# Projections of a two-layer trunk: float32 operands multiplied directly, five places for weight blocks, the output product begun by halves

## The chip, the cores and the metric

One Trainium2 chip, all 8 cores, one program. Every core holds the whole model and computes 32 of the 256 tokens to the end; nothing is exchanged between cores. The metric is the time of the slowest core in microseconds (us). Four cores make a die (0 to 3, 4 to 7).

## The reference

Two layers over x (256 tokens x 1024, float32), each a mixer followed by an expert layer:

```
h = rmsnorm(x, norm_mix[l])
layer 0: proj = h @ w_in (3080 columns: q, k, v of two kinds of attention, and gates)
         x = x + concat(out_a, out_b) @ w_out          # forgetting + differential attention
layer 1: proj = h @ w_in (1536 columns: 16 query heads, 4 key/value heads)
         x = x + sliding_window_attention(...) @ w_out
h = rmsnorm(x, norm_ffn[l])
q = h @ w_q; per head two lists of 128 scores, top 16 of each, top 16 of the 256 sums
x = x + sum over 8 heads x 16 picks of softmax * gelu(u[e] . h) * v[e]    # u, v: 16384 x 1024
```

At the end one more rmsnorm. All is float32.

## The kernel before

**Tokens.** Layer 0's mixer takes queries of 128 tokens (`tt` = 0) and keys and values of all 256 (`tt` = 0, 1). Layer 0's experts take 128 tokens; layer 1 has 32 own tokens.

**Weights.** The matrices are cut into 21 blocks of 1024 rows x 512 columns (`BLOCK`, 2 MB each): six of layer 0's input (QD, KD, VD for differential, QF, KF, VF for forgetting attention), two of its output, four of its query matrix `pq`, then three, two and four of layer 1. SyncE (SP) loads them in the order of `LOAD_ORDER` into three places of `ring` (n mod 3). A load waits until the last product with the block that was in the place (`BEFORE`, `LAST_USE`). The last `pq` block of a layer goes to `ring_behind`, which lies on one of the two places of `w_hi`.

**The split product.** A block's product with 128 tokens goes over 8 chunks `c` of 128 rows. TensorE (PE) multiplies not the float32 words but `fp32r` parts: ScalarE (ACT) copies each quarter of a block into `w_hi` (`split_hi`, line 586), VectorE (DVE) takes three quarters of the rest `w_lo` in place (`split_lo`, L884) and GpSimd (POOL) one (L536). The normed tokens `h_t` are split likewise into `h_hi` and `h_lo` (L876), and so is the mixer's output into `mix_hi`, `mix_lo`. `split_product` then issues three matmuls per chunk, 512 columns wide: high by high (L1213), low tokens by high weights (L1220), and high tokens by low weights (L1228); in the output product, where the tokens come late, the last two change places (L1216, L1225).

**Order.** `FIRST` is the order written out by hand of layer 0's mixer, walked through by PE, ACT and DVE alike. PE's items are `in` (a whole product), `begin` (its chunks 0 to 3, the rest follow at `in`), `f` (gates, plain float32 matmuls, L1267), `T` (transposes), and `step` k (the logits of head pair k, the transposed probabilities of pair k-2 (L1319) and the product with the values of pair k-3 (L1332)). In an `in` item block QD and QF have 128 tokens, the other four 256, so there are 10 products of 8 chunks. The items at the end were: step 7, step 8, `begin out` 0, step 9, `begin out` 1, step 10, `mixT` 0, `mixT` 1. `begin out` opened the sum of an output half with one matmul by the identity (L1260); `mixT` turns the mixer's output. `mixT` 0 waits for `mix_ready`, which DVE gives at the end of its step 7, after an inverse root of 11 short instructions and four multiplications (L983).

**After it.** PE turns x, forms the queries head by head (`queries`, L1356: 16 float32 matmuls for one head) and the scores (L1370); DVE picks the experts. POOL fetches each pick (1 MB for 128 tokens) by an indirect DMA into one of 7 slots (L548), when pick i-7 has been added; DVE takes the dot product (L1049), ACT the gate and a diagonal matrix (L720), and PE adds the pick by two matmuls of 128x512 float32 (`add_picks`, L1381). Layer 0 has 128 picks, layer 1 has 32. Layer 1's input blocks are loaded when pick 124 of layer 0 is added.

Of the kernel before, what the change touches and what calls it, by code (L numbers as in the profile page):

```python
# [20 lines left out]
F32R = mybir.dt.float32r  # L21
# [6 lines left out]
P = 128  # L28
# [35 lines left out]
RING = 3  # L64
SBUF_ALIGN = 32

SPLIT = [at for at in BLOCK if at[0] != "pq"]
SPLITS = {at: m for m, at in enumerate(SPLIT)}
HI_RING = 2
QUARTERS = 4  # L70
DVE_QUARTERS = 3
POOL_QUARTER = [0 if at[:2] == ("in", 1) else QUARTERS - 1 for at in SPLIT]


PLACE = [n % RING for n in range(len(BLOCK))]
for _l in range(2):
    PLACE[BLOCK["pq", _l, 3]] = RING + SPLITS["out", _l, 0] % HI_RING

BEFORE = [max([m for m in range(n) if PLACE[m] == PLACE[n]], default=None) for n in range(len(BLOCK))]
for _l in range(2):  # L80
    BEFORE[BLOCK["pq", _l, 3]] = BLOCK["out", _l, 0]
LOADS = [PLACE[:n + 1].count(PLACE[n]) for n in range(len(BLOCK))]
LOAD_ORDER = list(BLOCK.values())
for _l in range(2):
    _n = BLOCK["pq", _l, 3]
    LOAD_ORDER.remove(_n)
    LOAD_ORDER.insert(LOAD_ORDER.index(BLOCK["pq", _l, 2]), _n)

HALVED = [BLOCK["in", l, 0] for l in range(2)]

H_SPLIT = [(0, tt, half) for tt in range(2) for half in range(2)] + [(2, 0, half) for half in range(2)]
# [36 lines left out]
def split(m, *quarters):  # L128
    return [("split", m, q) for q in quarters or range(QUARTERS)]


FIRST = split(0) + [("root",)] + split(1) + [("in", QD, 0)] + split(2) + [("in", KD, 0), ("in", KD, 1)] + split(3)
FIRST += [("f",), ("in", VD, 0), ("in", VD, 1), ("cum",), ("T", QD, 0), ("T", KD, 0), ("T", KD, 1)] + split(4)
FIRST += [("in", QF, 0), ("step", 0)] + split(5, 0) + [("begin", KF, 0), ("step", 1)] + split(5, 1)
FIRST += [("in", KF, 0), ("step", 2), ("T", QF, 0), ("T", KF, 0)] + split(5, 2) + [("begin", KF, 1), ("step", 3)] + split(5, 3)
FIRST += [("in", KF, 1), ("begin", VF, 0), ("T", KF, 1), ("step", 4)] + split(6, 0, 1) + [("in", VF, 0), ("step", 5)]
FIRST += split(6, 2) + [("begin", VF, 1), ("step", 6)] + split(6, 3) + [("in", VF, 1), ("step", 7), ("step", 8)] + split(7, 0)
FIRST += [("begin out", 0), ("step", 9), ("begin out", 1), ("step", 10), ("mixT", 0), ("mixT", 1)] + split(7, 1, 2, 3)
# [114 lines left out]
def trunk(nc, x, consts, masks, scan, gains, w_f, w, keys_t, uv0, uv1, out):  # L253
    uv = [uv0, uv1]
    with ExitStack() as ctx:
# [6 lines left out]
        def split_part(name, shape, of, at=0):  # L262

            return nc.alloc_sbuf_tensor_at(name, shape, F32R, offset=places[of] + 4 * at)

# [7 lines left out]
        w_hi = sb("w_hi", [P, HI_RING, C * COLS], F32R)  # L273
# [74 lines left out]
        mixed_at = SLOTS * 2 * D - 2 * D  # L348
# [20 lines left out]

        ring_behind = nc.alloc_sbuf_tensor_at("ring_behind", [P, HI_RING, C * COLS], F32, offset=places["w_hi"])  # L370
        w_lo = split_part("w_lo", [P, RING, C * COLS], "ring")
        h_hi = [split_part(f"h_hi{tt}", [P, C, P], "keys", tt * D) for tt in range(TT)]
        h_lo = [split_part(f"h_lo{tt}", [P, C, P], of) for tt, of in enumerate(("h_rows", "diag"))]
        mix_hi, mix_lo = split_part("mix_hi", [P, C, P], "diag"), split_part("mix_lo", [P, C, P], "h_rows")
        h_hi1, h_lo1 = split_part("h_hi1", [P, C, P], "diag"), split_part("h_lo1", [P, C, P], "h_rows")
        mix_hi1, mix_lo1 = (split_part(name, [P, C, P], "slots", at) for name, at in (("mix_hi1", mixed_at), ("mix_lo1", mixed_at + D)))

# [13 lines left out]
        w_full = [sem(f"w_full{s}") for s in range(RING + HI_RING)]  # L391
# [26 lines left out]
        mix_hi_ready = sem("mix_hi_ready")  # L418
        mix_lo_ready = sem("mix_lo_ready")
        w_hi_ready = sem("w_hi_ready")  # L420
        w_lo_ready = sem("w_lo_ready")
        w_lo_ready_pool = sem("w_lo_ready_pool")
        h_hi_ready = sem("h_hi_ready")
        h_lo_ready = sem("h_lo_ready")
# [15 lines left out]
        def block_place(n):  # L440
            place = PLACE[n]
            return ring[:, place, :] if place < RING else ring_behind[:, place - RING, :]

        def rows_of_w(n):
            return block_place(n).rearrange("p (c n) -> p c n", c=C)

        def quarter_of(m, q):

            n, cols = PLACE[BLOCK[SPLIT[m]]], slice(q * C * COLS // QUARTERS, (q + 1) * C * COLS // QUARTERS)
            return ring[:, n, cols], w_lo[:, n, cols], w_hi[:, m % HI_RING, cols]  # L450

        def split_rows(k, tt, half):

            cs = slice(4 * half, 4 * half + 4)
            hi, lo = (h_hi1, h_lo1) if k else (h_hi[tt], h_lo[tt])
            return h_t[:, cs, tt * P:(tt + 1) * P], hi[:, cs, :], lo[:, cs, :]
# [27 lines left out]
        def _(sp):  # L484
# [8 lines left out]
            def load_block(n):  # L493
                if BEFORE[n] is not None:
                    sp.wait_ge(mm_done, LAST_USE[BEFORE[n]] + 1)
                half = C * COLS // 2 if n in HALVED else 0
                if half:
                    sp.dma_start(block_place(n)[:, 0:half], w[n][:, 0:half]).then_inc(w_half, 16)
                sp.dma_start(block_place(n)[:, half:], w[n][:, half:]).then_inc(w_full[PLACE[n]], 16)
# [8 lines left out]
            for n in LOAD_ORDER[RING:LATE_BLOCK]:  # L508
                load_block(n)
                if n == BLOCK["pq", 0, 0]:  # L510

                    assert LAST_USE[BEFORE[n]] == J["in", VF, 1]
                    sp.dma_start(keys[:], keys_t[0]).then_inc(keys_in, 16)
            sp.wait_ge(pick_used, PICKS[0] - SLOTS + 3)
            for n in LOAD_ORDER[LATE_BLOCK:]:
# [47 lines left out]
        @block.scalar
        def _(act):
# [35 lines left out]

            def split_hi(m, q):
                n = BLOCK[SPLIT[m]]
                if q == 0 and n in HALVED:
                    act.wait_ge(w_half, 16 * (HALVED.index(n) + 1))
                elif q == (QUARTERS // 2 if n in HALVED else 0):
                    act.wait_ge(w_full[PLACE[n]], 16 * LOADS[n])
                if q == 0:
                    if m >= HI_RING:

                        act.wait_ge(mm_done, LAST_USE[BLOCK[SPLIT[m - HI_RING]]] + 1)  # L610
                raw, lo, hi = quarter_of(m, q)
# [129 lines left out]
            for at in H_SPLIT[0:2 * TT]:  # L741
                rows_hi(*at)
            for item in FIRST:
                if item[0] == "split":
                    split_hi(*item[1:])
                elif item[0] == "in":
# [9 lines left out]
                elif item == ("mixT", 1):  # L756
                    act.wait_ge(mix_turned, 1)
                    copy(mix_hi[:, 4:C, :], ps_tr[:, 0, :].rearrange("p (c t) -> p c t", c=4)).then_inc(mix_hi_ready, 1)
                elif item[0] == "mixT":
                    copy(mix_hi[:, 0:4, :], bank_of("mixT", 0).rearrange("p (c t) -> p c t", c=4)).then_inc(mm_out, 1)  # L760
                elif item[0] == "step":
                    attention_step(item[1])
# [3 lines left out]
            def split_some(at, *quarters):  # L766
                for q in quarters:
                    split_hi(SPLITS[at], q)

            split_some(("in", 1, 0), 0, 1)  # L770
            for at in H_SPLIT[2 * TT:]:
                rows_hi(*at)
            split_some(("in", 1, 0), 2, 3)
            all_squares(2, x_rows_new(0))
            split_some(("in", 1, 1), *range(QUARTERS))
            at = RSTD[2, 0]
            for half in range(2):
# [3 lines left out]
                if half == 0:  # L781
# [734 lines left out]
```

## Time and profile before

| | |
|---|---|
| median of 3 runs | 754.76 us (751.42 to 756.19) |
| profiled execution | 755.15 us; span of its slowest core (6) 753.3 us |
| spans of the cores | 741.5 to 753.3 us |
| mean granted clock of TensorE | 0.872 to 0.915 |
| busy: PE, DVE, ACT, POOL | 569.0, 409.0, 277.5, 204.1 us |
| bytes | 218.71 MB at 290 GB/s |
| chain that ended last | DMA 38%, PE 33%, DVE 13%, issue 10%, ACT 5% |

The profile is one execution on core 6. A busy share is a mean over stages with different limits, so the stages are read one by one. "Idle before, releaser" names what an engine waited for. The granted clock is a share of 2.4 GHz.

### The profile page before, as it was taken

How to read it: one execution, taken by the hardware profiler on the slowest of the kernel's cores; microseconds unless marked ns; L12 is line 12 of the kernel's file. 1: busy time of each engine (PE TensorE's matmuls, PEld its weight loads, DVE VectorE, ACT ScalarE, POOL GpSimd, SP SyncE). 2: the span in 40 equal slices, each digit the busy share in tenths (PEclk: the TensorE clock that was granted, in tenths of full speed). 3: DMA queues.
4: the chain of work that ended last, by engine and by line, in shares of the span. 5: the costliest groups of instructions: out<-in, count | busy, mean ns of one | idle time of the engine just before them, and what ended most of it. 6: DMA issues, size and time to landing. Idle time of an engine off the chain costs nothing.

```text
span 753.3 us, 6324 instructions; the slowest of 8 cores (741.5 to 753.3 us)
## 1 busy us (share of the span) xinstructions
PE 569.0 (76%) x1933; PEld 311.6 (41%) x1933; DVE 409.0 (54%) x987; ACT 277.5 (37%) x735; POOL 204.1 (27%) x182
## 2 busy tenths in 40 slices
PE   4899999999849657486486574866657898988875
PEld 3788777995313222132132221322213578551110
DVE  5675343753373473654735636434337748786444
ACT  5556442233242332242423332422226741243222
POOL 1311111122415324233143242333303132234310
PEclk9888888887979979989799799899997989887887
DMA  9945334899899999999999999999995869999993
GB/s 262 346 149 195 112 90 150 268 297 315 267 338 336 335 327 331 341 331 336 344 328 335 341 336 341 318 343 339 337 344 211 296 214 307 318 309 328 342 343 117
DMA packets 28017, 218.71 MB, mean 290 GB/s; under 512 B 3120, under 2 KB 3248, under 8 KB 4304
## 3 DMA queue, kind: packets, MB, share of 16 engines
q0 software_dynamic: 23040, 167.78, 66.5%
q1 hardware_dynamic: 4944, 50.53, 20.7%
q8 instruction: 15, 0.25, 0.1%
q14 instruction: 18, 0.15, 0.1%
HBM read 218.17 MB, written 0.13 MB: 290 GB/s over the span
## 4 chain that ended last, share of the span: by engine, by line
DMA 38%; PE 33%; DVE 13%; issue 10%; ACT 5%; POOL 1%; SPq 0%; POOLq 0%; ACTq 0%; DVEq 0%
DMA slots<-uv,route 35%; PE ps_lg L1381 13%; PE ps_mm L1356 5%; PE ps_mm L1213 3%; PE ps_mm L1220 3%; PE ps_mm L1228 3%; DMA ring<-w 2%; DVE w_lo L884 2%; ACT L716 1%; PE ps_lg L1305 1%; ACT diag L720 1%; POOL w_lo L536 1%; ACT gates L717 1%; DVE route L1028 1%; DVE route L1025 1%
## 5 line engine op out<-in xcount | busy, mean ns | idle before, releaser
L1381 PE MATMUL ps_lg<-slots,diag 128*128 128x512 f32 (+1 forms) x640 | 332.6, 663 | 150.9 <-ACT diag L720 149.5
L1049 DVE SCALAR_TENSOR_TENSOR product<-slots,h_rows 128x1024 bf16<-128x1024 f32 x160 | 194.1, 1224 | 240.8 <-DMA slots<-uv,route 240.7
L548 POOL DMA_INDIRECT slots<-uv,route x160 | 163.7, 1023 | 369.4 <-PE ps_lg L1381 300.1
L1381 PEld LDWEIGHTS ps_lg<-slots,diag 128*128 128x128 f32 (+1 forms) x640 | 112.1, 188 | 366.4 <-ACT diag L720 237.3
L716 ACT ACTIVATE gates<-dots 128x1 f32<-128x1 f32 x160 | 31.9, 200 | 252.0 <-DVE product L1049 251.8
L536 POOL TENSOR_TENSOR w_lo<-ring,w_hi 128x1024 fp32r<-128x1024 f32 x13 | 35.2, 2710 | 125.8 <-ACT w_hi L586 125.8
L720 ACT ACTIVATE diag<-cf,gates 128x128 f32<-128x128 f32 (+1 forms) x160 | 61.6, 385 | 5.2
L884 DVE TENSOR_TENSOR w_lo<-ring,w_hi 128x1024 fp32r<-128x1024 f32 x39 | 51.5, 1365 | 18.5 <-ACT w_hi L586 18.5
L586 ACT ACTIVATE w_hi<-ring 128x1024 fp32r<-128x1024 f32 x52 | 51.8, 1049 | 14.2 <-DMA ring<-w 14.2
L1213 PE MATMUL ps_mm<-w_hi,h_hi 128*128 128x512 f32 (+2 forms) x104 | 46.4, 449 | 6.5 <-ACT w_hi L586 4.8
L717 ACT ACTIVATE gates<-gates,route 128x1 f32<-128x1 f32 x160 | 47.1, 294 | 5.2
L1356 PE MATMUL ps_mm<-h_t,ring 128*128 128x128 f32 x384 | 48.9, 292 | 0.0
L1356 PEld LDWEIGHTS ps_mm<-h_t,ring 128*128 128x128 f32 x384 | 47.8, 207 | 0.4 <-issue 0.4
L1220 PE MATMUL ps_mm<-w_hi,h_lo 128*128 128x512 f32 (+2 forms) x104 | 45.0, 436 | 2.0 <-DVE h_lo L876 2.0
L1228 PE MATMUL ps_mm<-w_lo,h_hi 128*128 128x512 f32 (+2 forms) x104 | 28.1, 406 | 0.9 <-DVE w_lo L884 0.7
L1213 PEld LDWEIGHTS ps_mm<-w_hi,h_hi 128*128 128x128 f32 (+1 forms) x104 | 21.5, 207 | 13.8 <-issue 6.8
L1220 PEld LDWEIGHTS ps_mm<-w_hi,h_lo 128*128 128x128 f32 (+1 forms) x104 | 21.6, 208 | 8.4 <-DVE h_lo L876 2.3
L716 ACT ACT_TABLE_LOAD x10 | 12.8, 1283 | 29.3 <-DVE product L1049 29.3
L869 DVE TENSOR_TENSOR h_t<-ps_lg,cf 128x512 f32<-128x512 f32 x10 | 6.9, 691 | 29.5 <-PE ps_lg L1186 29.3
L1228 PEld LDWEIGHTS ps_mm<-w_lo,h_hi 128*128 128x128 f32 (+1 forms) x104 | 19.4, 192 | 6.8 <-DVE w_lo L884 1.6
L586 ACT ACTIVATE h_t<-ps_mm 128x256 f32<-128x256 f32 (+1 forms) x12 | 3.9, 326 | 41.3 <-PE ps_mm L1356 36.4
L1356 PEld LDWEIGHTS ps_mm<-h_t,ring_behind 128*128 128x128 f32 x128 | 17.4, 223 | 1.6 <-issue 1.6
(176 smaller groups left out, 486.2 us busy)
## 6 DMA issues: line engine op xcount, KB each, us to landing
ring<-w SPq DMA_DIRECT2D x17, 2048.0 KB, 10.3
ring<-w SPq DMA_DIRECT2D x4, 1024.0 KB, 11.6
ring_behind<-w SPq DMA_DIRECT2D x2, 2048.0 KB, 16.8
slots<-uv,route POOLq DMA_INDIRECT x160, 16.4
keys<-keys_t SPq DMA_DIRECT2D x2, 1024.0 KB, 12.9
gain<-gains SPq DMA_DIRECT2D x3, 512.0 KB, 16.2
route<-masks SPq DMA_DIRECT2D x1, 640.0 KB, 20.4
xo<-x SPq DMA_DIRECT2D x1, 512.0 KB, 5.8
```

The source lines that it names most:

```text
L548: pool.indirect_dma_start(out=slots[:, s * 2 * D:(s + 1) * 2 * D], out_offset=None, in_=uv[l], in_offset=bass.IndirectOffsetOnAxis(ap=idx[ ...
L586: return act.activation(dst, src, ACT.Copy, scale=scale)
L716: link(act.activation(gates[:, k:k + 1], dots[:, k:k + 1], ACT.Gelu_apprx_tanh))
L717: link(act.activation(gates[:, k:k + 1], gates[:, k:k + 1], ACT.Copy, scale=weight[:, k:k + 1]))
L720: act.activation(diag[:, i % DIAGS, 0:width], spread, ACT.Copy, scale=gates[:, k:k + 1]).then_inc(diag_ready, 1)
L884: dve.tensor_tensor(lo, raw, hi.bitcast(F32), ALU.subtract).then_inc(w_lo_ready, 1)
L1049: dve.scalar_tensor_tensor(out=product[:, k % 2, :], in0=slot(i)[0], scalar=1.0, in1=h_rows[:], op0=ALU.mult, op1=ALU.mult, accum_out=dots ...
L1213: pe.matmul(bank, rows_hi[:, c], hi[:, c], start=(c == 0 and not begun), stop=False)
L1220: pe.matmul(bank, rows_lo[:, c], hi[:, c], start=False, stop=False)
L1228: ins = pe.matmul(bank, rows_hi[:, c], lo[:, c], start=False, stop=(c == C - 1))
L1356: ins = pe.matmul(bank[:, b * P:(b + 1) * P], w[:, c, at:at + P], h_t[:, c, 0:P], start=(c == 0), stop=(c == C - 1))
L1381: ins = pe.matmul(ps_lg[0:width, half, :], diag[:, i % DIAGS, 0:width], slot(i)[1][:, half * COLS:(half + 1) * COLS], start=(k == 0), stop ...
```

## The change

The parts are gone: `w_hi`, `w_lo`, `h_hi`, `h_lo`, `mix_hi`, `mix_lo`, their semaphores, and every instruction that made them (`split_hi`, `rows_hi` on ACT, `split_lo`, `rows_lo`, `mix_rest` on DVE, `split_lo` on POOL). One matmul per chunk multiplies `h_t` by the block as it was loaded. `ring` has five places, all blocks are loaded in their order, and `ring_behind` is gone. The keys are loaded behind the last output block. `mixT` 0 comes right behind step 7, and `begin out` now also multiplies chunks 0 to 3 of its half.

```diff
-RING = 3
+RING = 5
...
 PLACE = [n % RING for n in range(len(BLOCK))]
...
+BEFORE = [n - RING if n >= RING else None for n in range(len(BLOCK))]
+LOADS = [n // RING + 1 for n in range(len(BLOCK))]
...
-FIRST += split(6, 2) + [("begin", VF, 1), ("step", 6)] + split(6, 3) + [("in", VF, 1), ("step", 7), ("step", 8)] + split(7, 0)
-FIRST += [("begin out", 0), ("step", 9), ("begin out", 1), ("step", 10), ("mixT", 0), ("mixT", 1)] + split(7, 1, 2, 3)
...
+FIRST += [("T", KF, 1), ("step", 4), ("in", VF, 0), ("step", 5), ("begin", VF, 1), ("step", 6), ("in", VF, 1), ("step", 7)]
+FIRST += [("mixT", 0), ("step", 8), ("begin out", 0), ("step", 9), ("begin out", 1), ("step", 10), ("mixT", 1)]
...
-            for n in LOAD_ORDER[RING:LATE_BLOCK]:
+            for n in range(3, LATE_BLOCK):
                 load_block(n)
-                if n == BLOCK["pq", 0, 0]:
...
+                if n == BLOCK["out", 0, 1]:
                     sp.dma_start(keys[:], keys_t[0]).then_inc(keys_in, 16)
...
-                copy(hi, raw).then_inc(w_hi_ready, 1)
...
-                dve.tensor_tensor(lo, raw, hi.bitcast(F32), ALU.subtract).then_inc(w_lo_ready, 1)
...
-                for c in chunks:
-                    pe.wait_ge(w_hi_ready, m * QUARTERS + c * QUARTERS // C + 1)
-                    pe.matmul(bank, rows_hi[:, c], hi[:, c], start=(c == 0 and not begun), stop=False)
...
-                        pe.matmul(bank, rows_lo[:, c], hi[:, c], start=False, stop=False)
...
-                        ins = pe.matmul(bank, rows_hi[:, c], lo[:, c], start=False, stop=(c == C - 1))
...
+            def product(bank, rows, at, chunks=range(C), cols=slice(0, COLS), begun=False):
+
+                n = BLOCK[at]
+                w = rows_of_w(n)[:, :, cols]
                 for c in chunks:
+                    if n in HALVED and c == 0:
+                        pe.wait_ge(w_half, 16 * (HALVED.index(n) + 1))
+                    elif c == (C // 2 if n in HALVED else chunks[0]):
+                        pe.wait_ge(w_full[PLACE[n]], 16 * LOADS[n])
+                    ins = pe.matmul(bank, rows[:, c], w[:, c], start=(c == 0 and not begun), stop=(c == C - 1))
                 return ins
...
             def project(b, tt, bank, chunks):
-                pe.wait_ge(h_hi_ready, 2 * tt + 2)
...
+                pe.wait_ge(h_t_ready, TURN[0, tt, 1] + 1)
+                return product(bank, h_t[:, :, tt * P:(tt + 1) * P], ("in", 0, b), chunks)
...
                 pe.matmul(begun["out", half], ident, xo[:, half * COLS:(half + 1) * COLS], start=True, stop=False)
+                pe.wait_ge(mm_out, J["mixT", 0] + 1)
+                product(begun["out", half], mix_t, ("out", 0, half), range(C // 2), begun=True)
...
-                split_product(begun["out", half], (mix_hi, mix_lo), ("out", 0, half), begun=True, rest_of_rows=(mix_lo_ready, 2), rows_late=True)\
...
+                product(begun["out", half], mix_t, ("out", 0, half), range(C // 2, C), begun=True).then_inc(mm_done, 1)
...
-                split_product(outs[half], (mix_hi1, mix_lo1), ("out", 1, half), begun=True, rest_of_rows=(mix_lo_ready, 3), rows_late=True).then_inc(mm_done, 1)
+                product(outs[half], mix_t1, ("out", 1, half), begun=True).then_inc(mm_done, 1)
```

## Rows read from the trace of the kernel before

**Rows 1.** Stretches of core 6: busy time of each engine, granted clock, DMA.

```profile
13.50:132.20 118.70, 113.92 (x490) 93.00 (x491) 62.09 (x128) 59.30 (x108) 21.64 (x8) 0.83 0.55 181
132.20:196.10 63.90, 61.30 (x333) 48.12 (x332) 34.70 (x107) 19.37 (x59) 14.59 (x15) 0.80 0.90 283
196.10:568.20 372.10, 238.29 (x475) 89.27 (x474) 188.40 (x447) 122.27 (x377) 115.97 (x113) 0.91 0.99 335
570.60:620.20 49.60, 41.68 (x197) 28.48 (x197) 34.57 (x48) 29.72 (x49) 16.76 (x9) 0.86 0.68 228
635.20:741.60 106.40, 89.71 (x298) 34.91 (x297) 64.56 (x184) 33.61 (x111) 33.14 (x32) 0.83 0.97 324
```

**Rows 2.** Chain of waits, 0 to 60 and 130 to 200: start, us, what.

```profile
3.44 18.45 DMA ring<-w
...
24.28 0.43 PE ps_mm L1220
...
28.61 1.81 PE ps_mm L1228 x8
...
35.86 4.22 PE ps_mm L1267 x32
...
44.29 2.10 PE ps_mm L1228 x8
...
168.57 8.40 PE ps_lg L1381 x16
```

**Rows 3.** TensorE by line and shape: count, busy us and mean ns, idle.

```profile
L1381 PE MATMUL ps_lg<-slots,diag 128*128 128x512 f32 x512 | 260.6, 651 | 135.2 <-ACT diag L720 133.8 <-issue 1.4
L1213 PE MATMUL ps_mm<-w_hi,h_hi 128*128 128x512 f32 x80 | 36.9, 461 | 5.0 <-ACT w_hi L586 4.8 <-ACT route L586 0.2
```

**Rows 4.** TensorE's float32 matmuls of 512 columns in order of time.

```profile
184.01 16.57 PE L1381 MATMUL ps_lg<-slots,diag 128*128 128x512 f32 x31 [1.42 <-ACT diag L720]
...
500.08 1.98 PE L1381 MATMUL ps_lg<-slots,diag 128*128 128x512 f32 x4 [1.13 <-ACT diag L720]
```

**Rows 5.** Tile slots: duration of L1381, min/median/max ns.

```profile
L1381 PE MATMUL ps_lg<-slots,diag x640: 592/592/1222, 168.4 to 745.4; 128*128 128x512 f32 x128, 128*32 128x512 f32 x32
```

**Rows 6.** Timeline of the start: transfers' issue and the first uses.

```profile
5.46 0.60 SPq L499 DMA_DIRECT2D ring<-w  x1
...
15.08 2.01 ACT L586 ACTIVATE w_hi<-ring 128x1024 fp32r<-128x1024 f32 x2 [0.66 <-DMA ring<-w]
...
31.52 3.90 ACT L586 ACTIVATE w_hi<-ring 128x1024 fp32r<-128x1024 f32 x4 [5.14 <-DMA ring<-w]
```

**Rows 7.** Timeline from step 7 to the end of layer 0's output product.

```profile
109.70 0.70 PE L1319 MATMUL ps_tr<-cf,slots 128*128 128x128 f32 x4
...
112.36 1.14 DVE L983 SCALAR_TENSOR_TENSOR gain<-gain,rstd,route 128x128 f32<-128x128 f32 x4
...
118.00 0.60 ACT L586 ACTIVATE mix_hi<-ps_mm 128x512 fp32r<-128x512 f32 x1 [3.56 <-PE ps_mm L1186]
...
131.99 0.70 PE L1186 MATMUL ps_lg<-cf,xo 128*128 128x128 f32 x4
```

**Rows 8.** Stretches with a lower granted clock.

```profile
185.00:190.00 5.00, 5.00 (x9) 2.11 (x8) 2.46 (x4) 3.14 (x12) 0.94 (x1) 0.66 0.48 157
...
608.00:613.00 5.00, 5.00 (x17) 3.94 (x17) 2.38 (x3) 1.10 (x2) 3.47 (x1) 0.73 0.37 154
```

**Rows 9.** GpSimd's fetches of picks: the eighth, the first that waits for a slot.

```profile
170.94 1.23 POOL L548 DMA_INDIRECT slots<-uv,route  x1 [14.09 <-PE ps_lg L1381]
```

**Rows 10.** Timeline of layer 1's mixer.

```profile
570.50 1.52 DVE L869 TENSOR_TENSOR h_t<-ps_lg,cf 128x512 f32<-128x512 f32 x2
...
593.93 1.26 PE L1186 MATMUL ps_mm<-cf,slots 32*128 32x32 f32 x12
...
606.32 0.79 PE L1213 MATMUL ps_tr<-w_hi,mix_hi 128*128 128x512 f32 x1 [1.11 <-ACT mix_hi L586]
...
619.40 0.60 PE L1186 MATMUL ps_lg<-cf,xo 128*128 128x128 f32 x4
```

More of the change, by code:

```diff
@@ L125 @@
 LEAD = 2
[L128 to L136, printed above, removed]
[L137 to L138 removed]
+FIRST = [("root",), ("in", QD, 0), ("in", KD, 0), ("in", KD, 1), ("f",), ("in", VD, 0), ("in", VD, 1), ("cum",)]
+FIRST += [("T", QD, 0), ("T", KD, 0), ("T", KD, 1), ("in", QF, 0), ("step", 0), ("begin", KF, 0), ("step", 1), ("in", KF, 0)]
+FIRST += [("step", 2), ("T", QF, 0), ("T", KF, 0), ("begin", KF, 1), ("step", 3), ("in", KF, 1), ("begin", VF, 0)]
+FIRST += [("T", KF, 1), ("step", 4), ("in", VF, 0), ("step", 5), ("begin", VF, 1), ("step", 6), ("in", VF, 1), ("step", 7)]
+FIRST += [("mixT", 0), ("step", 8), ("begin out", 0), ("step", 9), ("begin out", 1), ("step", 10), ("mixT", 1)]
 PART_ENDS = [[4, PICKS[0]], [4, 6, 10, PICKS[1]]]
@@ L347, in trunk @@
         den1, rden1 = part(KV_HEADS), part(KV_HEADS)
-        mixed_at = SLOTS * 2 * D - 2 * D
+        mix_t1 = part(C, P)
         part = pool_of(route, 6400)
@@ L367, in trunk @@
         ps_pv = psum("ps_pv", [P, 512])
[L370 to L376, printed above, removed]
+        mix_t = diag
         ident = cf[:, CF["ident"]]
@@ L438, in trunk @@
         act_step = sem("act_step")
-        def block_place(n):
-            place = PLACE[n]
-            return ring[:, place, :] if place < RING else ring_behind[:, place - RING, :]
         def rows_of_w(n):
[L445 to L456, printed above, removed]
+            return ring[:, PLACE[n], :].rearrange("p (c n) -> p c n", c=C)
         def mixed_copies(bank):
@@ L740, in _ @@
                     squares(src[:, half * COLS:(half + 1) * COLS], tt and 2 * DEPTH + 1, half)
-            for at in H_SPLIT[0:2 * TT]:
-                rows_hi(*at)
             for item in FIRST:
-                if item[0] == "split":
-                    split_hi(*item[1:])
-                elif item[0] == "in":
+                if item[0] == "in":
                     take_rows(*item[1:])
@@ L786, in _ @@
             ins.then_inc(mm_out, 1)
-            split_some(("out", 1, 0), 0)
             act.wait_ge(zeroed, 2)
@@ L1086, in _ @@
                     turned_out(0, tt, half)
-            for at in H_SPLIT[0:2 * TT]:
-                rows_lo(*at)
             for item in FIRST:
-                if item[0] == "split":
-                    split_lo(*item[1:])
-                elif item == ("root",):
+                if item == ("root",):
                     row_root(0)
@@ L1393, in _ @@
                 {"in": in_rows, "begin": begin_rows, "f": gates, "cum": cumulated, "T": turn_rows, "step": attention_step,
-                 "mixT": mix_turn, "begin out": begin_out, "split": lambda m, q: None, "root": lambda: None}[item[0]](*item[1:])
-            pe.wait_ge(mm_out, J["mixT", 0] + 1)
-            pe.wait_ge(mix_hi_ready, 1)
+                 "mixT": mix_turn, "begin out": begin_out, "root": lambda: None}[item[0]](*item[1:])
+            pe.wait_ge(mix_t_ready, 1)
             for half in range(2):
-                split_product(begun["out", half], (mix_hi, mix_lo), ("out", 0, half), begun=True, rest_of_rows=(mix_lo_ready, 2), rows_late=True)\
-                    .then_inc(mm_done, 1)
+                product(begun["out", half], mix_t, ("out", 0, half), range(C // 2, C), begun=True).then_inc(mm_done, 1)
             turn_out(0)
@@ L1407, in _ @@
                 turn_x(2, 0, half, xo)
-            pe.wait_ge(h_hi_ready, len(H_SPLIT))
+            pe.wait_ge(h_t_ready, TURN[2, 0, 1] + 1)
             for half in range(2):
-                rows = [part[:, :, 0:OWN] for part in (h_hi1, h_lo1)]
-                split_product(bank_of("q", half)[0:OWN, :], rows, ("in", 1, half), rest_of_rows=(h_lo_ready, len(H_SPLIT)))\
-                    .then_inc(mm_done, 1)
+                product(bank_of("q", half)[0:OWN, :], h_t[:, :, 0:OWN], ("in", 1, half)).then_inc(mm_done, 1)
             kv_banks = [bank_of(name)[:, 0:COLS // 2] for name in ("k", "v")]
             def keys_or_values(half, chunks):
-                return split_product(kv_banks[half], (h_hi1, h_lo1), ("in", 1, 2), chunks,
-                                     slice(half * COLS // 2, (half + 1) * COLS // 2))
+                return product(kv_banks[half], h_t[:, :, 0:P], ("in", 1, 2), chunks,
+                               slice(half * COLS // 2, (half + 1) * COLS // 2))
             keys_or_values(0, range(C)).then_inc(mm_done, 1)
```

146 lines of the change are left out of this document (8 added, 138 removed).

## The prediction

> **What bounds the kernel now.** I read the stretches first, then the chain of waits, then TensorE (PE) by line and shape. Up to 132.2 us PE is busy for 113.9 of 118.7 us at a clock of 0.83, up to 196.1 for 61.3 of 63.9, and the DMA share is 0.55 in the first of these [rows 1]. So layer 0's mixer and its routing are bound by PE. From 196.1 to 568.2 the DMA share is 0.99 at 335 GB/s, and from 635.2 to 741.6 it is 0.97 [rows 1]: there the fetches of picks bind, and PE's work is beside them. They can't begin early: from the eighth on each waits for PE to have added a pick [rows 9], so what PE loses before its first add moves the whole fetching stage. Layer 1's mixer is a chain of PE, ACT and DVE.
>
> The price of one chunk is the heart. A line of float32 matmuls shows twice the instructions that the code has: 128 picks x 2 halves are 256 matmuls, and layer 0's form of L1381 has 512 [rows 3]. The fp32r line shows one each: 10 products x 8 chunks, 80 [rows 3]. The pace of an fp32r one is 1.81/8 = 0.226 us at the full clock and 2.10/8 = 0.262 us at 0.81 [rows 2]. A float32 instruction of 512 columns takes 8.40/16 = 0.525 us in the burst at 168.57, in the stretch whose clock is 0.80 [rows 2, 1]. That is two fp32r ones. So a float32 matmul, two such instructions, costs 1.05 us at 0.81, and the three fp32r ones it replaces 0.787. At the full clock four take 1.98 us with a last one of 0.592, so (1.98 - 0.592)/3 = 0.463 each [rows 4, 5]: 0.925 per matmul against 0.679. **The direct product is a third dearer on PE: 0.262 us a chunk at 0.81, 0.246 at full clock.** What the change gives back is waits for parts, and ACT, DVE and POOL time, which were not the bound.
>
> **Part by part.**
>
> Start. QD's first product no longer waits for copies. The block's second half is there by about 15.1, the next block at 21.9 (3.44 + 18.45) [rows 6, 2]; two halves of 1 MB are 3.4 us apart if 2 MB take 6.8, so I take the first at 11.7. Eight chunks from there, the first five microseconds at half the clock (the low pace is 0.43 for one fp32r [rows 2], so 1.72 a chunk, 2.9 chunks; the other 5.1 at 0.925), end near 21.4, still ahead of the 21.9 at which KD's block lands. KD then starts at 22.0 without its split, and 16 chunks x 0.925 end at 36.8; before, the gates began at 35.86 [rows 2]. **+0.9.** Hidden in this: a cold stretch that KD had before, and which goes because PE no longer idles ahead of it.
>
> VD, QF, KF, VF: 16 + 8 + 16 + 16 = 56 chunks x 0.262 = **+14.7**. From 40.1 to step 7 PE hardly idles, so no wait is there to be saved. The splits on ACT, DVE and POOL go at nothing; they were covered by this same PE work.
>
> Layer 0's output product. Before, from the end of step 7 (109.7) to the last of the sum (132.2, under the turn of x) took 22.5 us [rows 7]. After, `mixT` 0 stands right behind step 7, but DVE is ready only at 112.36 + 1.14 = 113.5 [rows 7], so PE stands for 3.8 us, where before it did step 8 and the first `begin out`. Queued behind that stall is everything on PE. The sum: stall 3.8; `mixT` 0 0.54; step 8's 4 transposes and 8 value matmuls 0.53 + 1.05; first half of an output 1.05 + 4 x 1.05 = 5.25 (the identity matmul is float32 too, 2 x 0.525); step 9 1.6; second 5.25; step 10 1.05; DVE's copy and `mixT` 1 0.9; ACT's copy 0.6 [rows 7] and its wake 0.1; 8 chunks 8.4. Together 29.1: **+6.6**. Only 8 x 0.525 = 4.2 of it is the dearer matmul; the rest is the moved wait, less the small idle that the early chunks fill. Ends of this term: +2.8 if DVE were done in time, +6.6.
>
> Clock after that stall. PE's wait of 1.42 us before 184.01 was followed by 5 us at 0.66 [rows 4, 8]. The same after 3.8 us: (0.81 - 0.66)/0.81 of some 5 to 7 us, **+1.3** (ends 0 and 1.7).
>
> Loads. Blocks 3 and 4 go out at once instead of behind the products of blocks 0 and 1; the stretch's DMA share is 0.55, and PE is the bound, so earlier blocks give nothing. The keys and `pq` blocks come earlier too. Routing: the same float32 matmuls at the same clock, 0.
>
> Layer 1's mixer. Before, DVE's splits set it up to 593.93, when the queries are turned [rows 10]. After, PE does: h_t is ready at 572.0; 16 query chunks and, at half the width, 8 for k and 4 for v make 22 x 0.925 = 20.4, plus 2.2 for about 4.3 us at the low clock: 594.6, **+0.6**. The middle is a chain of ACT and DVE without a split on it, 0. The output product took 606.32 to 619.40 = 13.1 us, the first 4.4 at the low clock (of the stretch from 608, 5 x 0.27 / 0.5 = 2.7 us are at half clock [rows 10, 8]). After: 16 x 0.925 + 2.1 = 16.9, **+3.8**.
>
> DMA relief in layer 1. From 635.2 to 741.6 the queues moved 106.4 x 324 = 34.5 MB [rows 1]; 32 picks are 33.6. The other 0.9 MB were `pq` blocks, which now load before: at most 2.8 us, at least 0 where the picks are paced by their indices. I take **-2**.
>
> Sum: 0.9 + 14.7 + 6.6 + 1.3 + 0.6 + 3.8 - 2 = **+25.9**. The profiled execution has 755.15 us (2 more than its span), so 781.0. It stands 0.4 above the median of the runs, which changes nothing here: 781.
>
> **Rivals.**
>
> A. The clock comes free (ends as no change). The granted 0.81 is a limit of this load: 0.262 us for an fp32r matmul from 44 us on, 0.80 in the routing [rows 2, 1]. If ACT, DVE and POOL fall silent and it is lifted, everything on PE there runs at 1.0: between 40.1 and 132.2, 72 chunks cost 66.6 instead of 56.7, the other 35.4 us shrink to 28.8, the moved wait adds 3.8, so +7.1; routing from 132.2 to 184 gains 9.7; with the start and layer 1 the sum is +0.4, some 755.6. Against it: the routing is plain float32, with the splits silent, and has 0.80 [rows 1]. By that row I give it 4%. The Trainium skill ("TensorE: Matmul & The Clock Gate", Part 1) has a limit of 13/16 on a die with three cores busy, driven by current and so by the data; by it the denser PE work here could meet the limit no later than now, and the trace's 0.81 in both kinds of matmul agrees.
>
> B. The early loads hurt. Five blocks are now outstanding at the start. If they share the queues instead of following one another, KD's block comes late by up to the time of one more block (31.5 - 21.9 = 9.6 us [rows 6, 2]), and PE stands: 791. Against it: the third block, out at 5.46, landed at 31.5, when the second had been there for 9.6 us [rows 6]; they came in turn. 6%. The Trainium skill ("DMA: Bandwidth & Descriptors", Queues, rings and completion order) has descriptors of one ring taken in ring order, which speaks against it too.
>
> C. The loss is partly absorbed: stall, cold stretch and layer 1 cost nothing, only 0.9 + 14.7 + 2.8 stay, and relief is whole, -2.8: +15.6, 770.8. 7%; for it speaks that attention steps now have longer products between them, so that their results are always there.
>
> **The numbers.** Forecast 781, 82%; A 4%, B 6%, C 7%; 1% for a gain that I can't name. Range: low is the sum without the stall and its cold stretch (-5.1), with whole relief (-0.8), a warmer layer 1 (-2), and the runs' own spread (-3.3): 769.5. High: the limit of 0.81 met earlier in KD's product (up to +2), no relief (+2), spread (+1.4), and part of B: 788. Within 1% (747.2 to 762.3), about what a measurement can't tell from no change: A and a tail of C, 5%. Faster: the unnamed gain and a tail of A, 2%. Slower: the rest, 93%.
>
> **What would show it.** The products as 288 instructions of one new line (128 matmuls of 512 columns and 16 of 256, x2), 0.525 us apart at 0.81. Gates beginning near 36.8; the eighth fetch near 194.5 instead of 170.94; a wait of PE for DVE's L983 line of about 3.8 us ahead of `mixT` 0; the stage from first add to the last of layer 0 as long as before, 0.99 DMA; layer 1's output product 16.9 us. Wrong would make it: a float32 matmul of these shapes at another pace than L1381's, a clock above 0.81 before 190 us, or a fetching stage that shortens when it starts later.

## The result

The changed kernel is slower: 780.84 us (median of 10 runs, 776.36 to 788.95) against 754.51 (10 runs), a ratio of 1.0354 with an interval of 1.0314 to 1.0394. The profiled execution took 779.91 us, 24.8 more than that of before. The ratio goes by the executions in which neither die (four cores) lags the other at a lower clock; of the changed kernel's thirteen these are three, with 779.91, 780.80 and 781.80 us. The page of the profile after, slowest core 5: busy time of each engine, and the chain that ended last.

```profile
span 778.0 us, 5905 instructions; the slowest of 8 cores (757.3 to 778.0 us)
PE 583.8 (75%) x1789; PEld 283.3 (36%) x1789; DVE 344.5 (44%) x939; ACT 225.2 (29%) x677; POOL 172.4 (22%) x169
DMA 36%; PE 31%; issue 17%; DVE 10%; ACT 4%; POOL 1%; SPq 0%; POOLq 0%; ACTq 0%; DVEq 0%
```

DVE lost 64 us of work, ACT 52 and POOL 32, and PE, with 144 instructions fewer, has 15 us more. The products by shape (line 1042, as in [rows 3]):

```profile
L1042 PE MATMUL ps_mm<-ring,h_t 128*128 128x512 f32 x160 | 83.7, 683 | 2.2 <-DMA ring<-w 2.0 <-ACT route L511 0.2
L1042 PE MATMUL ps_mm<-ring,diag 128*128 128x512 f32 x32 | 17.4, 703 | 0.7 <-ACT diag L511 0.7
```

160 instructions are the 80 chunks, two each. Their price is in the chain of waits after, which answers to [rows 2, 7] (start, us, what):

```profile
3.28 18.47 DMA ring<-w
...
21.88 14.10 PE ps_mm L1042 x32
35.99 4.26 PE ps_mm L1083 x32
40.25 16.81 PE ps_mm L1042 x32
...
58.11 0.54 PE ps_mm L1024 x4
...
123.61 1.02 PE ps_pv L1148 x8
...
127.10 1.15 DVE gain L843 x4
...
128.29 0.87 PE ps_mm L1024 x4
129.17 0.85 PE ps_tr L1135 x4
130.02 1.60 PE ps_pv L1148 x8
131.62 1.36 PE ps_mm L1074 x2
132.98 4.20 PE ps_mm L1042 x8
...
146.85 8.71 PE ps_mm L1042 x16
```

VD's 32 instructions take 16.81 us, 0.525 each at the clock of 0.81; KD's take 14.10, 0.441 at full clock. KD's block lands at 21.75 (3.28 + 18.47), as before (21.89). Between 123.61 + 1.02 = 124.63 and 128.29 PE waits 3.65 us for DVE's four multiplications (`gain` L843), and the four small groups behind it take 4.7 us where the prediction's sum has 3.2: a stretch at a lower clock, which I call cold.

Where the time lies, by core: the first fetch of a pick, from there to the end of layer 0's picks (POOL's memset), from there to layer 1's first fetch, the rest, and the span. Means over eight cores; the rows of the second and the third chip are of the experiments below.

| us | first fetch | picks, layer 0 | mixer, layer 1 | rest | span |
|---|---|---|---|---|---|
| before | 147.1 | 420.5 | 64.0 | 116.6 | 748.3 |
| after | 169.0 | 418.0 | 66.3 | 116.0 | 769.3 |
| slowest core before, 6 | 148.2 | 422.4 | 64.5 | 118.1 | 753.3 |
| slowest core after, 5 | 171.6 | 423.4 | 65.5 | 117.6 | 778.0 |
| second chip: before | 137.2 | 414.9 | 63.9 | 116.2 | 732.1 |
| second chip: after (after_again) | 156.9 | 414.9 | 66.1 | 116.5 | 754.3 |
| fourth_pass | 155.0 | 416.9 | 70.8 | 115.7 | 758.4 |
| old_order | 152.5 | 414.1 | 64.5 | 115.0 | 746.1 |
| ring3 | 154.2 | 417.0 | 64.4 | 117.3 | 752.9 |
| half_chunks | 116.2 | 414.7 | 49.2 | 116.1 | 696.2 |
| l1_direct | 137.6 | 415.1 | 61.2 | 116.5 | 730.5 |
| mixed | 138.7 | 414.9 | 61.7 | 116.3 | 731.7 |
| third chip: after (after_third) | 156.8 | 415.4 | 65.7 | 116.2 | 754.1 |
| old_order_2 | 152.6 | 414.1 | 65.6 | 115.4 | 747.7 |
| late_mix | 153.5 | 413.6 | 65.3 | 115.4 | 747.8 |
| l1_direct_2 | 137.7 | 414.3 | 61.5 | 115.3 | 728.8 |

The loss is ahead of the first fetch, and the picks' stage only hands it on.

On two cores most of it is missing. Stretches of core 2 and core 5 of the changed kernel, 60 to 110 us (columns as [rows 1]):

```profile
60.00:110.00 50.00, 48.28 (x179) 28.62 (x177) 13.12 (x44) 18.19 (x56) 0.00 (x0) 1.00 0.46 160
```

```profile
60.00:110.00 50.00, 49.31 (x137) 26.64 (x138) 11.20 (x36) 14.12 (x39) 0.00 (x0) 0.81 0.35 136
```

Core 2 had the full clock, issued 179 matmuls where core 5 issued 137, and first fetched at 152.20 (146.18 before); core 3 likewise at 152.53. The other six fetched first at 171.6 to 176.6. In layer 1's mixer it is the other way round: it takes 73.3 and 72.9 us on cores 2 and 3, at 0.81 and less, and 62.4 to 65.5 on the six, so its mean of 66.3 is no level of any core. The slowest core is the metric, so the two don't help.

The clock also moved on the six. Core 5 before and after, 40 to 60 us:

```profile
40.00:60.00 20.00, 17.97 (x85) 14.43 (x84) 14.70 (x29) 14.44 (x22) 4.12 (x2) 1.00 0.52 171
```

```profile
40.00:60.00 20.00, 19.77 (x51) 9.58 (x50) 3.25 (x13) 5.78 (x12) 0.00 (x0) 0.81 0.93 312
```

Before, the clock first fell to 0.81 at 61 us on cores 0 to 3, at 65 on 4 and 5 and at 36 on 6 and 7; after, at 19 us on cores 0, 1, 6 and 7, at 35 on 4 and 5, and on 2 and 3 not before 508. Between 18 and 125 us the six cores were at 0.81 for 100 us in the mean where they had been for 71 before. By my estimate from these rows (29 us more, each with 0.19 of it lost) 5.5 us of the loss on the six cores is this and not the added work. Each is one execution, and whether the change brought the fall forward is not shown.

### The profile page after: what moved, and what is told of

Same layout as the page of the kernel before. It is cut to its first block, busy times and chain, and to the rows that moved or that the text cites. A ratio compares the mean times of both kernels' runs of the same rounds, so it can differ in the third digit from the quotient of the medians.

```text
span 778.0 us, 5905 instructions; the slowest of 8 cores (757.3 to 778.0 us)
## 1 busy us (share of the span) xinstructions
PE 583.8 (75%) x1789; PEld 283.3 (36%) x1789; DVE 344.5 (44%) x939; ACT 225.2 (29%) x677; POOL 172.4 (22%) x169
## 3 DMA queue, kind: packets, MB, share of 16 engines
q1 hardware_dynamic: 4944, 50.53, 18.9%
## 4 chain that ended last, share of the span: by engine, by line
DMA 36%; PE 31%; issue 17%; DVE 10%; ACT 4%; POOL 1%; SPq 0%; POOLq 0%; ACTq 0%; DVEq 0%
DMA slots<-uv,route 34%; PE ps_mm L1042 12%; PE ps_lg L1197 10%; PE ps_mm L1172 5%; DMA ring<-w 2%; PE ps_lg L1121 1%; ACT L623 1%; ACT diag L627 1%; PE ps_pv L1148 1%; DVE route L885 1%; DVE route L888 1%; POOL slots L478 1%; DVE route L889 1%; ACT gates L624 1%; DVE route L856 1%
## 5 line engine op out<-in xcount | busy, mean ns | idle before, releaser
L1197 PE MATMUL ps_lg<-slots,diag 128*128 128x512 f32 (+1 forms) x640 | 320.2, 640 | 164.3 <-ACT diag L627 164.1
L623 ACT ACTIVATE gates<-dots 128x1 f32<-128x1 f32 x160 | 31.9, 200 | 253.9 <-DVE product L909 253.7
L1042 PE MATMUL ps_mm<-ring,h_t 128*128 128x512 f32 (+2 forms) x208 | 101.3, 646 | 3.0 <-DMA ring<-w 2.0
L1172 PE MATMUL ps_mm<-h_t,ring 128*128 128x128 f32 x512 | 66.2, 294 | 1.4 <-issue 1.4
L1172 PEld LDWEIGHTS ps_mm<-h_t,ring 128*128 128x128 f32 x512 | 64.7, 209 | 4.2 <-issue 4.2
L1042 PEld LDWEIGHTS ps_mm<-ring,h_t 128*128 128x128 f32 (+1 forms) x208 | 40.4, 199 | 56.0 <-issue 52.2
L511 ACT ACTIVATE slots<-ps_mm,rstd 128x512 f32<-128x512 f32 (+2 forms) x14 | 9.1, 655 | 72.6 <-PE ps_mm L1042 72.6
L623 ACT ACT_TABLE_LOAD x10 | 12.8, 1283 | 29.4 <-DVE product L909 29.4
L1042 PE MATMUL ps_mm<-ring,diag 128*128 128x512 f32 x32 | 17.4, 703 | 0.7 <-ACT diag L511 0.7
L1042 PE MATMUL ps_tr<-ring,slots 128*128 128x512 f32 x32 | 17.0, 698 | 1.1 <-ACT slots L511 1.1
L563 ACT ACTIVATE slots<-ps_lg,neg_max 128x256 f32<-128x256 f32 x16 | 7.4, 469 | 25.0 <-DVE neg_max L814 25.0
L909 DVE DVE_READ_ACCUMULATOR product<-slots,h_rows 128x1 f32 x160 | 13.1, 82 | 0.0
## 6 DMA issues: line engine op xcount, KB each, us to landing
slots<-uv,route POOLq DMA_INDIRECT x160, 16.8
```

Of the source, the lines that this page charges most:

```text
L511: return act.activation(dst, src, ACT.Copy, scale=scale)
L623: link(act.activation(gates[:, k:k + 1], dots[:, k:k + 1], ACT.Gelu_apprx_tanh))
L909: dve.scalar_tensor_tensor(out=product[:, k % 2, :], in0=slot(i)[0], scalar=1.0, in1=h_rows[:], op0=ALU.mult, op1=ALU.mult, accum_out=dots ...
L1042: ins = pe.matmul(bank, rows[:, c], w[:, c], start=(c == 0 and not begun), stop=(c == C - 1))
L1172: ins = pe.matmul(bank[:, b * P:(b + 1) * P], w[:, c, at:at + P], h_t[:, c, 0:P], start=(c == 0), stop=(c == C - 1))
L1197: ins = pe.matmul(ps_lg[0:width, half, :], diag[:, i % DIAGS, 0:width], slot(i)[1][:, half * COLS:(half + 1) * COLS], start=(k == 0), stop ...
```

## The experiments

They ran on two other chips than the first comparison, and there the kernel before takes 738.7 to 740.7 us. So each is set against the runs of before and of the changed kernel on its own chip.

**The changed kernel again** (no edit).

> The changed kernel once more, as the measure for the others on the same chip. Both theories: 780.8 us within 3, first fetch of a pick at 171 to 176 us on the cores whose clock is 0.81, and at about 152 on a core whose clock stays at 1.0.

760.29 us against 740.73, ratio 1.0249 (1.0209 to 1.0289). The clock is 0.97 to 1.0 from 60 to 110 us on every core, and the first fetch is at 156.9. The absolute time missed: the clock was higher. The loss is 19.6 us here and 26.3 on the first chip. But 0.81 isn't absent here: between 18 and 125 us the cores were at it for 21 us in the mean, against 6 in before_again.

**The kernel before again** (no edit).

> The kernel before, for its trace beside the others. In the last batch the changed kernel and its variants ran at a clock of mostly 1.0 between 40 and 200 us, where the first profiles had 0.81. Theory (the limit of 0.81 belongs to the chip and the moment, not to the kernel): this one too has 1.0 there if the others of this batch do, its first fetch at about 138 to 142 us instead of 148. Rival (float32 work draws less than split work and so runs at a higher clock): it has 0.81 and a first fetch at 148.

Its clock from 60 to 110 us on core 1 is 0.98:

```profile
60.00:110.00 50.00, 47.88 (x248) 38.73 (x247) 25.21 (x66) 27.55 (x67) 7.51 (x3) 0.98 0.38 137
```

The other cores have 0.95 to 1.00. So the split kernel, with ACT, DVE and POOL at work, runs at nearly the full clock there too: the level differs by the chip or the moment. That float32 work is granted more than split work is not borne out.

**The fourth pass.**

> The kernel before, with a fourth fp32r product in every chunk, low tokens by low weights: PE has the four passes of the direct product, and everything else (splits on ACT, DVE and POOL, three places, order) is that of before. My theory (the count of passes on PE is the loss): layer 0's mixer +72 x 0.262 = 18.9 us, layer 1's output product +16 x 0.226 = 3.6, layer 1's queries 0 to 1, together 22.5 to 23.5, so 777 to 778. Rival (the loss comes from the loads, the places or the removed splits): within 3 us of the kernel before, 755 to 758.

```diff
...
                     else:
                         weights_lo(c)
-                        ins = pe.matmul(bank, rows_hi[:, c], lo[:, c], start=False, stop=(c == C - 1))
+                        pe.matmul(bank, rows_hi[:, c], lo[:, c], start=False, stop=False)
+                    ins = pe.matmul(bank, rows_lo[:, c], lo[:, c], start=False, stop=(c == C - 1))
```

764.56 us, ratio 1.0316 (1.0269 to 1.0364), 23.8 us slower than before. The new line 1229 stands in the trace beside the old ones (PE by line and shape):

```profile
L1213 PE MATMUL ps_mm<-w_hi,h_hi 128*128 128x512 f32 x80 | 34.2, 428 | 2.9 <-ACT w_hi L586 2.5 <-ACT route L586 0.4
L1228 PE MATMUL ps_mm<-w_lo,h_hi 128*128 128x512 f32 x80 | 31.9, 398 | 0.0
L1229 PE MATMUL ps_mm<-w_lo,h_lo 128*128 128x512 f32 x80 | 31.9, 398 | 0.0
```

PE has no idle time ahead of it; it comes on top. With the splits, the three places and the old order all kept, adding the one fp32r pass makes the kernel as slow as the change does, and 4 us more. The first query moves from 123.1 to 141.0 (mean of the cores), 17.9 us; 72 passes at 0.226 are 16.3, and between 18 and 125 us the cores were at 0.81 for 14.5 us instead of 6.0, which is some 1.6 more by estimate. So the passes are enough for the loss of the mixer of layer 0; what the change gives back lies mainly in layer 1's mixer, 66.1 against 70.8. There the fourth pass cost 6.9, more than the 3.6 to 4.6 that I expected; why is open.

**Half of the chunks.** This kernel leaves out the odd chunks of every sum, so its output is wrong; only its time is of use.

> The changed kernel with only the even chunks of each product, so half the sum is left out and TensorE has two passes' worth of time per chunk instead of four. Theory (these matmuls are on the path one for one in VD to the output product and in layer 1): VD on starts 7 us earlier, then 28 and 8 chunks fewer at 0.88 to 1.05, and 8 + 11 fewer in layer 1, at most -57; what attention's own chain then costs is unknown, so 35 to 55 us faster than the changed kernel. Rival (the loss is not in these passes, or the loads bind at once): less than 20 us faster.

```diff
-                for c in chunks:
+                for c in list(chunks)[::2]:
...
-                    ins = pe.matmul(bank, rows[:, c], w[:, c], start=(c == 0 and not begun), stop=(c == C - 1))
+                    ins = pe.matmul(bank, rows[:, c], w[:, c], start=(c == 0 and not begun), stop=(c == C - 2))
```

702.81 us (702.13 to 709.43), some 57 below the changed kernel on the same chip: the first fetch 40.6 earlier, layer 1's mixer 16.8 shorter, the other two stages as they were. That is at the end of what one for one allows (57), above the 35 to 55 that I named: the matmuls are on the path down to half their number. Between 18 and 125 us the cores were at 0.81 for 13.6 us less, some 2.6 of the 57 by estimate.

**The old order.**

> The changed kernel with the order of before at the end of layer 0's mixer: mixT 0 behind step 10, and all 8 chunks of both output halves behind it. My theory (the moved wait costs by itself): in the changed kernel's trace the stretch from the end of step 7 to the end of the output product has 30.9 us against 22.5 before, 4.2 of the difference being the dearer matmuls; so 4.2 us come back, 776.6, the stretch has 26.7 us and no wait for the line of DVE's multiplications of 3.7 us. Rival (the early chunks fill PE's waits and pay for the stall): slower by up to 1 us, 781 to 782.

```diff
-FIRST += [("mixT", 0), ("step", 8), ("begin out", 0), ("step", 9), ("begin out", 1), ("step", 10), ("mixT", 1)]
+FIRST += [("step", 8), ("begin out", 0), ("step", 9), ("begin out", 1), ("step", 10), ("mixT", 0), ("mixT", 1)]
...
-                pe.wait_ge(mm_out, J["mixT", 0] + 1)
-                product(begun["out", half], mix_t, ("out", 0, half), range(C // 2), begun=True)
```

756.91 us, ratio 1.0211 (1.0153 to 1.0269). Chain of waits on its slowest core:

```profile
112.88 0.44 PE ps_tr L1133 x4
113.31 0.85 PE ps_pv L1146 x8
...
121.15 0.46 PE ps_mm L1024 x4
121.63 0.61 ACT diag L511
122.24 0.69 issue
122.93 14.38 PE ps_mm L1042 x32
```

The output product is in one piece, and PE's longest wait between step 7 and it is 0.81 us; from the first matmul of `mixT` 0 to the first query it takes 17.9 us (mean), against 14.4 before. The difference, 3.5, is 16 chunks by one fp32r pass more. The repetition, with the changed kernel beside it:

> old_order once more, since its ratio was loose (1.015 to 1.027). Theory: 3.5 to 5 us or 0.5 to 0.6% faster than the changed kernel. Rival: the same within 0.2%.

757.61 us, ratio 1.0247 (1.0223 to 1.0271).

> The changed kernel, as the measure for late_mix and old_order_2 on this chip. Ratio to the kernel before 1.025 if the clock is near 1.0 between 40 and 155 us, 1.035 if it is 0.81 there.

759.75 us, ratio 1.0273 (1.0250 to 1.0297), nearer to the first of the two. The times of the two orders differ by 2.1 and in the first batch by 3.4 us, with intervals that overlap; the first fetch comes 4.2 and 4.4 us earlier in the two (152.6 against 156.8, 152.5 against 156.9). By the trace the moved wait costs what was expected; by the time alone the theory isn't separated from the rival.

**`mixT` 0 behind step 9.**

> The changed kernel with mixT 0 behind step 9 instead of step 7, then both early output halves, step 10 and mixT 1: the early chunks stay, the wait is covered by two steps. Theory (the early chunks are worth nothing but the stall that they brought): the stretch from the first matmul of mixT 0 to the first query was 25.5 us (mean of the cores) in the changed kernel and 17.9 in old_order, whose mixT 0 starts 2.7 later, so old_order is about 4.5 us ahead; this one lies 3 to 5 us ahead of the changed kernel, within 1 of old_order. Rival (the early chunks fill waits of the last steps): 1 to 2 us ahead of old_order.

```diff
-FIRST += [("mixT", 0), ("step", 8), ("begin out", 0), ("step", 9), ("begin out", 1), ("step", 10), ("mixT", 1)]
+FIRST += [("step", 8), ("step", 9), ("mixT", 0), ("begin out", 0), ("begin out", 1), ("step", 10), ("mixT", 1)]
```

755.76 us, ratio 1.0230 (1.0204 to 1.0257), 4.0 us ahead of the changed kernel, as the theory has it. Against old_order_2 it is 1.9 us ahead by the time, which the rival said, with intervals that overlap, and 0.9 behind by the first fetch (153.5 against 152.6). So the place of `mixT` 0 cost some 4 us; what the early chunks are worth is within 2 us and stays open.

**Three places.**

> The changed kernel with three places for blocks instead of five. My theory (loads are early enough with either, PE is the bound): 781 within 2 in layer 0's mixer; after it the pq blocks load behind the output product and beside the first fetches, as before, which may cost layer 1 up to 3 us: 781 to 784. Rival 1 (five outstanding loads hurt the start): faster, 776 or less. Rival 2 (the five places are what keeps the loss small): 790 or more.

```diff
-RING = 5
+RING = 3
```

759.60 us, ratio 1.0240 (1.0193 to 1.0287), 0.7 below the changed kernel, the same within the intervals. Neither rival: the number of places is worth nothing that the times show. The 781 of the expectation missed, as in after_again, by the clock.

**Layer 1's input direct.**

> The kernel before, with layer 1's input product alone direct: its three blocks aren't split, one float32 matmul per chunk. In the changed kernel's trace the stretch from h_t to the turn of the queries takes 19.3 us, against 21.9 before, where VectorE's splits set it. Theory (there the split is on the path, so the direct product pays even with four passes): 2.6 us faster than before, 0.3%. Rival (the chain behind it absorbs it, or PE's extra pass eats it): the same within 0.5.

```diff
-SPLIT = [at for at in BLOCK if at[0] != "pq"]
+SPLIT = [at for at in BLOCK if at[0] != "pq" and not (at[:2] == ("in", 1))]
...
-                split_product(bank_of("q", half)[0:OWN, :], rows, ("in", 1, half), rest_of_rows=(h_lo_ready, len(H_SPLIT)))\
-                    .then_inc(mm_done, 1)
+                product(bank_of("q", half)[0:OWN, :], h_t[:, :, 0:OWN], ("in", 1, half)).then_inc(mm_done, 1)
```

737.00 us against 738.73 (12 and 22 runs), ratio 0.9969 (0.9945 to 0.9992): 1.7 us or 0.3% faster than the kernel before, and so than both. Layer 1's mixer is 61.2 us against 63.9. The timeline of PE on its slowest core has the product and the turn of the queries behind it with no wait:

```profile
559.47 14.54 PE L1237 MATMUL ps_mm<-ring,h_t 128*32 128x512 f32 x41
573.85 1.89 PE L1237 MATMUL ps_lg<-ring,h_t 128*128 128x256 f32 x8
575.67 1.27 PE L1171 MATMUL ps_mm<-cf,slots 32*128 32x32 f32 x12
```

In the kernel before, on the same chip, DVE stood there in the chain of waits with two blocks of splits:

```profile
559.44 5.60 DVE w_lo L884 x3
567.27 9.13 DVE w_lo L884 x6
```

> l1_direct once more, perhaps on another chip. Theory: ratio 0.997 to the kernel before, since its gain lies in layer 1's input products (mean of the cores 61.2 against 63.9 us between the end of layer 0's picks and layer 1's first fetch), where the clock was near 1.0 on both chips. Rival (a gain of that chip's states alone): 1.000.

737.68 us against 739.63, ratio 0.9976 (0.9953 to 0.9998), layer 1's mixer 61.5. Both intervals end just below 1, so the gain is small but stands in both; it is 1.7 and 2.0 us of time for 2.4 to 2.7 of the stage.

**QD direct as well.**

> As l1_direct, and block QD too is multiplied directly (TensorE waits for KD's block there anyway), all else split as before. Theory: 2.6 us from layer 1 and 1.6 us from a KD product that starts without a cold stretch, together 4.2 us or 0.55% faster than before, and so faster than both kernels. Rival (the loads of blocks bind at the start, so that QD's product gives nothing): as l1_direct.

```diff
-FIRST = split(0) + [("root",)] + split(1) + [("in", QD, 0)] + split(2) + [("in", KD, 0), ("in", KD, 1)] + split(3)
+FIRST = [("root",)] + split(0) + [("in", QD, 0)] + split(1) + [("in", KD, 0), ("in", KD, 1)] + split(2)
...
+                if b == QD:
+                    pe.wait_ge(h_t_ready, TURN[0, tt, 1] + 1)
+                    return product(bank, h_t[:, :, tt * P:(tt + 1) * P], ("in", 0, b), chunks)
```

737.03 us, ratio 0.9960 (0.9932 to 0.9989), as l1_direct. The theory's second half falls: the gates begin at 34.8 us with either (mean). KD's product waits for its block and for the copy of it in both, which I take for the reason.

## Why the prediction was right

It said 781.0; the median is 780.8. That is closer than its steps were, and part of it is luck. Point by point, slowest core against slowest core, which is 5 after and 6 before:

- **Price of a chunk**: 1.05 at the clock of 0.81, held (16.81/16). At full clock I took 0.925 from a row of four; KD's product gives 0.88 (14.10/16). So the surcharge over three fp32r passes (0.679) is 0.20 there and not 0.246.
- **Start, +0.9**: +0.1 on core 5 (gates at 35.99 against 35.86 [rows 2]), but the mean of the eight is 37.6 against 34.9, +2.7. The step failed there, in two ways. On cores 0, 1, 6 and 7 the clock was 0.81 from 19 us on, so that KD's product took 16.8 to 16.9 us instead of the 13.9 of core 5. On cores 3 and 4 QD's product ran at full clock from its start, where I had five microseconds at half of it, and was done by 19 us; PE then stood for 3.0 us ahead of KD's block, and four of KD's instructions took 0.85 us instead of 0.43. I had KD's cold stretch vanish. Core 5 had neither. The line of core 0, 22 to 36 us:

```profile
22.00:36.00 14.00, 14.00 (x28) 5.86 (x27) 2.37 (x8) 0.69 (x1) 0.00 (x0) 0.81 1.02 304
```

- **56 chunks, +14.7**: from the start of the gates to the end of step 7, 88.6 us against 73.8, +14.8. Held.
- **Output product of layer 0, +6.6 and +1.3**: 155.57 - 124.63 = 30.9 against 22.5, +8.4. The wait was 3.65 us for 3.8, and the cold stretch behind it 1.5 for 1.3. Held. The Trainium skill ("TensorE: Matmul & The Clock Gate", HAM oscillation) has PE fall to its low clock after a gap in its work; this trace agrees for this gap, with 0.87 us for four transposes that took 0.54 at 58.11.
- **Routing, 0**: core 5 after took 38.6 us from the end of the product to the first add of a pick, core 6 before 36.4. But these are different cores: from the first query to the first add core 5 took 37.1 us and had 36.0 before, and cores 0, 1 and 4 took 33.98, 33.98 and 34.65 after, 33.98, 33.98 and 34.75 before. So the term held, but for 1.1 us on core 5. The timeline of PE after shows what its routing has beside the work:

```profile
181.22 0.41 PE L1172 MATMUL ps_mm<-h_t,ring 128*128 128x128 f32 x1 [1.06 <-issue]
...
183.16 5.72 PE L1172 MATMUL ps_mm<-h_t,ring 128*128 128x128 f32 x32
...
189.24 4.44 PE L1172 MATMUL ps_mm<-h_t,ring 128*128 128x128 f32 x32
```

  PE stood twice for nothing that the profile shows (1.06 and 0.33 us), in the midst of a product, while seven fetches had just gone out; then 32 instructions took 5.72 instead of 4.44, at a granted clock of 0.63 between 183 and 189 us. Core 6 before has one such stand, of 0.42 us. The cause of the standing is open.
- **Picks of layer 0, handed on**: from the first fetch on 423.4 against 422.4, in which what routing differs by is counted, and 418.0 against 420.5 in the mean. Held, but with a spread of cores of 5 us to either side: core 5 was the fastest core before and the slowest after, core 6 lost only 14 us.
- **Layer 1, +4.4**: the stage took 65.5 against 64.5, +1.0. The term for the output product held, 16.85 against 13.08 = +3.8:

```profile
596.85 17.57 PE L1042 MATMUL ps_mm<-ring,h_t 128*32 128x512 f32 x48 [0.78 <-DVE h_t L755]
...
616.08 1.27 PE L1024 MATMUL ps_mm<-cf,slots 32*128 32x32 f32 x12
...
627.79 17.01 PE L1042 MATMUL ps_tr<-ring,slots 128*128 128x512 f32 x32 [1.11 <-ACT slots L511]
...
644.64 0.60 PE L1024 MATMUL ps_lg<-cf,xo 128*128 128x128 f32 x4
```

  The term for the queries missed its sign: from h_t (596.8) to their turn 19.3 us, not 22.5, against 21.9 before [rows 10], so -2.6 for +0.6. The price of 0.925 was too high and the clock was up sooner than I had it. Here the direct product pays, and l1_direct shows it alone.
- **DMA relief, -2**: the stretch from layer 1's first fetch on became 0.6 shorter, not 2. Mis-sized.

Against the forecast the terms are off by -0.8 (start), +0.1, +0.5 (output product), +1.0 (picks with routing), -3.4 (layer 1) and +1.4 (relief), which nearly cancel (-1.2). Two sums of the text are a little off: the low end of the range adds up to 769.8, not 769.5, and A's terms to +0.7, not +0.4.

The larger luck is in the clock. The rows were core 6's, which before the change had 0.81 from 36 us on; core 5 after has it from 35, so the two compare like with like. Core by core the first query comes 25.7 to 29.4 us later on the six cores, 27.4 in the mean, where the terms up to it add up to 23.5; the late gates and the earlier fall of the clock are not in that sum. On cores 2 and 3 it comes 6.9 and 5.3 later. The sign and the main term are shown: fourth_pass brings the loss with nothing else changed, and half_chunks takes more than it away.

**The rivals.** B (the early loads hurt) falls: KD's block lands when it did, and ring3 takes the same time. C (absorbed) falls: the stall, its cold stretch and layer 1's output product were paid. A (the clock comes free) happened on two cores, whose clock was above 0.81 before 190 us, one of the signs that I had named for being wrong. Core 2's first query came 6.9 us later than before (138.36 against 131.5), where A had 8.0. But core 2 ended 14.5 us later than before and not 0.4: 8.8 of it came in layer 1's mixer, where its clock was 0.81 or less. Nor is the free clock the doing of silent engines: ACT, DVE and POOL are as silent on the six cores that had 0.81, and before_again has it with all of them at work. Why two cores of a die were spared is open. Where both kernels ran mostly at the full clock the change costs 2.5 to 2.7%, not 3.5%.

## What to carry to other kernels

Count a line's instructions against the matmuls of the code before pricing an operand type: in this trace a float32 matmul shows twice, each half at 0.525 us where an fp32r one takes 0.262 (0.441 and 0.226 at full clock), so it costs four against a split product's three, and where PE was the bound no relief of the other engines paid that. Where an engine that makes the parts sets the end, as in layer 1's input product, the dearer direct form was the faster one: choose per product, not per kernel. A step moved ahead of its operand's time stalled all that stood behind it in PE's order (3.65 us here); look up when the releasing instruction ends before moving it. And compare a core with itself, and its clock with its clock, before a difference of slowest cores is read as the price of a change.

## What the runs showed of the hardware

- The kernel before met a TensorE clock of 0.81 on all cores of one chip from 65 to 180 us, and 0.95 to 1.0 in the mean from 60 to 130 us on a second; it took 754.5 us on the first and 738.7 to 740.7 on the second and a third. The changed kernel on the first chip had both levels at once, cores 2 and 3 at 1.0 from 60 to 110 us and the rest at 0.81. The Trainium skill ("TensorE: Matmul & The Clock Gate", Part 1) ties a level of 13/16 to a whole die; here two cores of a die stood above it for the whole stretch, so the measurement decides.
- The level of 0.81 came and went by pairs of cores, 0 and 1, 2 and 3, 4 and 5, 6 and 7: in both traces of the first chip the two of a pair fell within 0.3 us of one another (19.1 and 18.9, 35.3 and 35.1, 19.2 and 19.4 after the change), and in the thirteen executions of the changed kernel the mean clocks of a pair differ by at most 0.016, those of the two pairs of a die by up to 0.04.
- A gap ahead of a product was followed by a low clock in some cases and not in others. Ahead of KD's block in after_again, cores 0, 1 and 6 stood for 2.8 to 3.8 us and then took 0.85 us for each of the next six or seven instructions; core 7 stood for 3.5 us and took 0.43 from the second on.
- A fourth fp32r pass over 80 chunks adds its own time and no wait: 31.9 us of overlapping durations, the same as the third.
